# A two-layer decoder trunk on one core: the two token blocks pass each layer boundary one behind the other

## The chip, the cores and the metric

One core of one Trainium2 chip runs the whole program. TensorE multiplies, VectorE and ScalarE work on tiles, GpSimd and the sync engine (SP) mainly issue transfers; the engines run side by side, each through its own list in order, and wait for each other by semaphores. The metric is the device time of one execution in microseconds; the time shown is the median of the runs.

## What is computed

256 tokens of width 1024 go through two layers. Each layer is a gated merge of four token mixers, followed by a channel mixer (dense in layer 0, two of eight experts per token in layer 1), and a last normalisation:

```python
def rmsnorm(x, g):
    return x * rsqrt(mean(x * x, axis=-1) + 1e-6) * g

for layer in range(2):
    h = rmsnorm(x, ln_mix_g[layer])
    q, k, v, cb, cc, cx, p, u, sv, gates = split(h @ w_in[layer])
    branches = [attention(q, k, v, sinks), conv(cb, cc, cx), pool(p), u * (tril(sgu_w) @ sv + sgu_b)]
    merged = sum(sigmoid(gates[n]) * (branches[n] @ w_branch[n]) for n in range(4))
    x = x + merged @ w_out[layer]
    h = rmsnorm(x, ln_ffn_g[layer])
    x = x + (swiglu(h) if layer == 0 else moe_swiglu(h))
return rmsnorm(x, ln_final_g)
```

## The kernel before

The tokens are two blocks of 128 (`TB`), the width eight chunks of 128 (`DC`). Weights come in units of 128 x 2048 (1 MiB), loaded by SP into a ring of six slots (`RAW1`) in the order in which TensorE uses them; a unit's slot is loaded again once `unit_used` says that TensorE is done with it. Each product is made of three: ScalarE copies a unit into a rounded high part (`split_hi`, L331), VectorE subtracts to get the low part (`split_lo`, L339), both two units ahead (`ahead`), and `mm3` (its matmuls at L1249) multiplies high by high, high by low and low by high. The activations `h` are split the same way, into `h_hi` and `h_lo`.

A unit can be used in two ways. In `project` the weights stand still and both blocks stream past them (48 products of 256 columns, and the result is already turned). In the value units of the spatial-gating branch (`sv`, units 9 and 10 of a mixer), the gates, the output product and `down` a token block stands still and 512 columns of weights stream (24 products per block for two units).

At a layer boundary `update_x` (VectorE) adds the sum to `xs`, block 0 after `sum0_done`, block 1 after the last unit. `norm` follows, for both blocks in one: ScalarE squares each block with a running sum (L488) and takes the root (L491), VectorE takes the reciprocal with one correcting step (L787 and after), ScalarE scales block 0 and VectorE block 1 into `xn`. Then `turn_rows` (TensorE, L1287) turns the 16 pieces of 128 x 128 into the eight PSUM banks, ScalarE copies each chunk of 256 columns into `h_hi` (`turned_hi`, L467) and VectorE subtracts into `h_lo` (`turned_lo`, L770); the first `project` takes each chunk as it comes. TensorE has this order of work, which is written out by hand:

```python
                turn_rows(2 * layer)
                project(u0 + 0, bank[0][:, :], norm_no=2 * layer)
                project(u0 + 1, bank[1][:, :])
```

In a mixer 15 projection units are followed by 24 gate and branch units and four of the output product; attention, convolution, pooling and spatial gating are done between them on VectorE and ScalarE, with small products on TensorE (scores, `turn_probs`, `values`). The value units lie between the second block's scores and `turn_probs(1)`, the turning of that block's probabilities. The dense mixer has 11 slabs of 256 hidden columns: gate and up units projected, Silu on ScalarE, the product on VectorE, its split into `pair_hi` and `pair_lo`, and `down` into four banks. The router after layer 1's mixer has its own use of the turned rows; the experts' phase after it and the final normalisation are as they are in either kernel.

## Time and profile before

| | |
|---|---|
| median of the runs | 1537.81 us (3 runs, 1536.88 to 1538.62) |
| the profiled execution | 1537.93 us |
| its span, first to last instruction | 1536.4 us |
| TensorE busy | 1483.2 us |
| VectorE busy | 1099.9 us |
| ScalarE busy | 905.1 us |

Times are from the start of the span. The start is the first 16 us, mixer 0 runs to 275.8, the dense mixer to 472.3, mixer 1 to 738.5, the router to about 760, and the experts to the end. Matmuls are pipelined and their ends are modelled, so a matmul's listed duration is longer than the distance to the next one, and the distance is what counts. PEclk is the granted clock of TensorE: 1.00 is 2.4 GHz, 0.50 is 1.2 GHz.

### The profile page before, as it was taken

How to read it: one execution, taken by the hardware profiler on the slowest of the kernel's cores; microseconds unless marked ns; L12 is line 12 of the kernel's file. 1: busy time of each engine (PE TensorE's matmuls, PEld its weight loads, DVE VectorE, ACT ScalarE, POOL GpSimd, SP SyncE). 2: the span in 40 equal slices, each digit the busy share in tenths (PEclk: the TensorE clock that was granted, in tenths of full speed). 3: DMA queues.
4: the chain of work that ended last, by engine and by line, in shares of the span. 5: the costliest groups of instructions: out<-in, count | busy, mean ns of one | idle time of the engine just before them, and what ended most of it. 6: DMA issues, size and time to landing. Idle time of an engine off the chain costs nothing.

```text
span 1536.4 us, 21608 instructions
## 1 busy us (share of the span) xinstructions
PE 1483.2 (97%) x7850; PEld 1272.1 (83%) x7850; DVE 1099.9 (72%) x968; ACT 905.1 (59%) x871; POOL 36.2 (2%) x49
## 2 busy tenths in 40 slices
PE   6999999899998999999699999999999999999996
PEld 6998888899998998888678888888888888888884
DVE  5666656554445665655588888989888888888996
ACT  5445335543335444334477777778777777777774
POOL 0000000000000000000010000000000000000100
PEclk9999999999999999999699999999999999999999
DMA  7444547466664444544689999999999999999991
GB/s 285 168 152 178 199 164 260 146 226 208 214 220 150 165 159 169 213 164 173 252 320 410 388 391 366 399 367 390 385 365 400 365 392 383 368 392 361 400 358 41
DMA packets 61651, 426.52 MB, mean 278 GB/s; under 512 B 6880, under 2 KB 6880, under 8 KB 12448
## 3 DMA queue, kind: packets, MB, share of 16 engines
q1 hardware_dynamic: 55440, 402.99, 68.9%
q0 software_dynamic: 5872, 21.76, 3.6%
q10 hardware_dynamic: 288, 1.05, 0.2%
q8 instruction: 37, 0.61, 0.1%
q14 instruction: 14, 0.11, 0.0%
HBM read 411.61 MB, written 14.16 MB: 277 GB/s over the span
## 4 chain that ended last, share of the span: by engine, by line
PE 95%; DVE 2%; ACT 2%; issue 1%; DMA 0%; DVEq 0%; SPq 0%; ACTq 0%
PE bank L1249 92%; PE bank L1604 1%; PE bank L1287 1%; ACT merged L488 1%; PE bank L1558 0%; DVE w_lo_mix L339 0%; PE bank L1331 0%; DMA xs<-x 0%; ACT merged L467 0%; DVE xs L762 0%; ACT w_hi L331 0%; PE bank L1410 0%; DVE route L762 0%; DVE stat L762 0%; DVE w_lo_moe L339 0%
## 5 line engine op out<-in xcount | busy, mean ns | idle before, releaser
L339 DVE TENSOR_TENSOR w_lo_mix<-raw,w_hi 128x2048 fp32r<-128x2048 f32 (+1 forms) x287 | 597.9, 2108 | 218.1 <-ACT w_hi L331 218.0
L331 ACT ACTIVATE w_hi<-raw 128x2048 fp32r<-128x2048 f32 (+1 forms) x407 | 721.4, 1810 | 4.2 <-DMA raw<-stream 3.4
L1249 PE MATMUL bank<-w_hi,pair_hi 128*128 128x512 f32 x920 | 367.9, 400 | 0.0
L1249 PE MATMUL bank<-w_hi,pair_lo 128*128 128x512 f32 x920 | 360.2, 392 | 0.0
L339 DVE TENSOR_TENSOR w_lo_moe<-raw,w_hi 128x2048 fp32r<-128x2048 f32 x120 | 271.5, 2284 | 0.0
L1249 PE MATMUL bank<-w_lo_mix,pair_hi 128*128 128x512 f32 x604 | 236.2, 391 | 0.0
L1249 PE MATMUL bank<-h_hi,w_hi 128*128 128x256 f32 x768 | 219.9, 286 | 0.8 <-DVE h_lo L770 0.8
L1249 PE MATMUL bank<-h_lo,w_hi 128*128 128x256 f32 x768 | 218.5, 284 | 0.0
L1249 PE MATMUL bank<-h_hi,w_lo_mix 128*128 128x256 f32 x768 | 218.4, 284 | 0.0
L1249 PEld LDWEIGHTS bank<-w_hi,pair_lo 128*128 128x128 f32 x920 | 173.1, 188 | 37.0
L1249 PEld LDWEIGHTS bank<-w_hi,pair_hi 128*128 128x128 f32 x920 | 173.5, 189 | 32.7
L1249 PEld LDWEIGHTS bank<-h_hi,w_hi 128*128 128x128 f32 x768 | 148.8, 194 | 2.2 <-issue 1.6
L1249 PEld LDWEIGHTS bank<-h_lo,w_hi 128*128 128x128 f32 x768 | 148.7, 194 | 0.4
L1249 PEld LDWEIGHTS bank<-h_hi,w_lo_mix 128*128 128x128 f32 x768 | 148.5, 193 | 0.0
L1249 PE MATMUL bank<-w_hi,act_hi 128*128 128x512 f32 x352 | 137.2, 390 | 3.2 <-DVE act_lo L762 3.2
L1249 PE MATMUL bank<-w_hi,h_hi 128*128 128x512 f32 x352 | 139.4, 396 | 0.9
L1249 PE MATMUL bank<-w_hi,h_lo 128*128 128x512 f32 x352 | 137.2, 390 | 0.0
L1249 PE MATMUL bank<-w_lo_mix,h_hi 128*128 128x512 f32 x352 | 137.1, 390 | 0.0
L1249 PE MATMUL bank<-w_hi,act_lo 128*128 128x512 f32 x352 | 137.0, 389 | 0.0
L1249 PEld LDWEIGHTS bank<-w_lo_mix,pair_hi 128*128 128x128 f32 x604 | 114.2, 189 | 21.6
L1249 PE MATMUL bank<-w_lo_moe,pair_hi 128*128 128x512 f32 x316 | 123.2, 390 | 0.0
L467 ACT ACTIVATE act_hi<-bank 128x256 fp32r<-128x256 f32 x88 | 33.9, 385 | 132.7 <-PE bank L1604 132.7
(157 smaller groups left out, 1288.4 us busy)
## 6 DMA issues: line engine op xcount, KB each, us to landing
raw<-stream SPq DMA_DIRECT2D x383, 1024.0 KB, 5.3
slot_rows<-slot_buf POOLq DMA_DIRECT2D x14, 512.0 KB, 7.0
slot_buf<-slot_rows POOLq DMA_DIRECT2D x7, 512.0 KB, 8.4
y_rows<-merged POOLq DMA_DIRECT2D x7, 512.0 KB, 4.8
weights_small<-layer_weights POOLq DMA_DIRECT2D x2, 768.0 KB, 7.3
xs<-x SPq DMA_DIRECT2D x1, 1024.0 KB, 5.5
weights_small<-gains POOLq DMA_DIRECT2D x2, 512.0 KB, 7.2
out<-merged ACTq DMA_DIRECT2D x2, 512.0 KB, 2.7
```

The source lines that it names most:

```text
L331: last = nc.scalar.activation(w_hi[:, start:start + cols.stop - cols.start], raw_of(s)[:, cols], ACT.Copy)
L339: last = nc.vector.tensor_tensor(lo_of(s)[:, cols], raw_of(s)[:, cols], w_hi[:, start:start + cols.stop - cols.start].bitcast(F32), ALU.su ...
L467: return nc.scalar.activation(dst, src, ACT.Copy, scale=scale)
L488: last = nc.scalar.activation(xn[:, b, :], xs[:, b, :], ACT.Square, accum_out=stat[:, b:b + 1])
L1249: return nc.tensor.matmul(dst, lhs_t, rhs, start=start, stop=stop)
L1287: last = nc.tensor.transpose(bank[k][:, b * P:(b + 1) * P], xn[:, b, k * P:(k + 1) * P], ident)
L1604: last = nc.tensor.transpose(bank[2][:, f * P:(f + 1) * P], gate_flat[:, f * P:(f + 1) * P], ident)
```

## The change

The two blocks are normalised, turned and split each for itself. The last units of the output product and of `down` are reordered so that block 0's sum is complete before block 1's, and block 0's rows are turned inside the last unit's products for block 1 (`turn_x`). The first work of the next part is then done per block, with token blocks stationary: in a mixer the value units, which become its units 0 and 1 (the others move back by two, `source`), in the dense mixer the first slab (`slab0`), whose gate and up products come out with tokens in rows and are turned afterwards (`turn_slab0`). `norm` works on halves of 512 columns: squares per half, a correcting step in three operations instead of five, both scalings on ScalarE. The turned chunks of a block lie two to a bank, and VectorE waits for both copies of a bank. `xs` is loaded in two halves, the first ahead of everything, and SP's loads of the first stream are written out instead of looped. In the mixer `turn_probs(1)` and `values(1)` move back by one projection, and the spatial mixing, whose banks the scores also use, waits for VectorE to have read the scores (`neg_max_ready`). The router turns its rows as before, after all four halves. Left out below are the renamed semaphores, the shifted numbers of units and evacuations, and the final normalisation, which keeps its old form.

```diff
+        def source(s):
+            for layer in range(LAYERS):
+                u = s - mixer_base(layer)
+                if 0 <= u < 2:
+                    return s + SV_UNITS
+                if 2 <= u < SV_UNITS + 2:
+                    return s - 2
+            return s
+        def turned_x(i, k):
+            n = (4 if i == 1 else 0) + k // 2
+            return bank[n][:, k % 2 * P:(k % 2 + 1) * P]
...
-            sp.dma_start(vec[:, :], small).then_inc(vec_loaded, 16)
-            sp.dma_start(xs[:, :, :], x).then_inc(x_loaded, 16)
...
+            for b in range(TB):
+                sp.dma_start(xs[:, b, :], x[:, b, :]).then_inc(x_loaded[b], 16)
+                if b == 0:
+                    sp.dma_start(vec[:, :], small).then_inc(vec_loaded, 16)
+                sp.dma_start(raw[:, b, :], stream1[source(b)]).then_inc(landed1[b], 16)
+            for s in range(TB, UNITS1):
+                if s >= RAW1:
+                    sp.wait_ge(unit_used, s - RAW1 + 1)
+                sp.dma_start(raw[:, s % RAW1, :], stream1[source(s)]).then_inc(landed1[s % RAW1], 16)
...
+            def norm(i, b):
+                def half_of(a, half):
+                    return a[:, b, half * 512:half * 512 + 512]
+                n = TB * i + b
+                if i == 0 and b == 0:
+                    act.wait_ge(vec_loaded, 16)
+                if b == 0:
+                    nc.scalar.activation(stat[:, 72:73], ident[:, 0:1], ACT.Sqrt)
                 if i == 0:
...
+                    act.wait_ge(x_loaded[b], 16)
+                for half in range(2):
+                    if i:
+                        act.wait_ge(x_updated, 4 * (i - 1) + 2 * b + half + 1)
+                    col = 2 * b + half
+                    nc.scalar.activation(half_of(xn, half), half_of(xs, half), ACT.Square,
+                                         accum_out=stat[:, col:col + 1]).then_inc(squares_ready, 1)
+                act.wait_ge(variance_ready, n + 1)
+                nc.scalar.activation(stat[:, 8 + b:9 + b], stat[:, 6 + b:7 + b], ACT.Sqrt,
+                                     scale=-1.0).then_inc(root_ready, 1)
+                act.wait_ge(rstd_ready, n + 1)
+                for half in range(2):
+                    copy(half_of(xn, half), half_of(xs, half), stat[:, 12 + b:13 + b]).then_inc(xn_ready, 1)
+            def turned_hi(i, b, gain):
                 for k in range(DC):
-                    act.wait_ge(h_turned, DC * i + k + 1)
-                    copy(h_hi[:, k, :], bank[k][:, 0:T],
+                    act.wait_ge(x_turned, 4 * (TB * i + b) + k // 2 + 1)
+                    copy(h_hi[:, k, b * P:(b + 1) * P], turned_x(i, k),
                          vec[:, gain + k:gain + k + 1]).then_inc(h_hi_ready, 1)
...
+                def keep_sv(b):
+                    if b == 0:
+                        act.wait_ge(sv_done, layer + 1)
+                    else:
+                        act.wait_ge(unit_used, u0 + 2)
+                    copy(t3[:, b * 512:(b + 1) * 512], bank[4 + b][:, :]).then_inc(act_evac, 1)
+                norm(2 * layer, 0)
                 if layer == 0:
                     split_hi(act, 0)
-                turned_hi(2 * layer, V_MIX_G + DC * layer)
+                turned_hi(2 * layer, 0, V_MIX_G + DC * layer)
                 if layer == 0:
-                    for s in range(1, AHEAD):
-                        split_hi(act, s)
+                    split_hi(act, 1)
+                norm(2 * layer, 1)
+                turned_hi(2 * layer, 1, V_MIX_G + DC * layer)
                 ahead(u0 + 0)
+                keep_sv(0)
                 ahead(u0 + 1)
-                evac(0, qkv_s[:, 0:512], bank[0][:, :])
+                keep_sv(1)
...
+                def silu0(b):
+                    if b == 0:
+                        act.wait_ge(slab0_done, 1)
+                    else:
+                        act.wait_ge(unit_used, base + 2)
+                    nc.scalar.activation(gate_buf[:, 0, b * 256:(b + 1) * 256], bank[2 * b][:, 0:256],
+                                         ACT.Silu).then_inc(silu0_ready if b == 0 else silu_ready, 1)
+                for b in range(TB):
+                    norm(1, b)
+                    turned_hi(1, b, V_FFN_G)
+                silu0(0)
                 ahead(base)
                 ahead(base + 1)
...
+                silu0(1)
...
+                step(0, slab0=True)
+                step(1)
...
+            def norm(i, b):
+                n = TB * i + b
+                def col(c):
+                    return stat[:, c + b:c + b + 1]
+                dve.wait_ge(squares_ready, 2 * n + 1)
+                link(ts(col(4), stat[:, 2 * b:2 * b + 1], -4.0 / D, -4.0 * EPS, ALU.mult, ALU.add))
+                dve.wait_ge(squares_ready, 2 * n + 2)
+                ts(col(6), stat[:, 2 * b + 1:2 * b + 2], -4.0 / D, col(4), ALU.mult, ALU.add).then_inc(variance_ready, 1)
+                dve.wait_ge(variance_ready, n + 1)
+                dve.wait_ge(root_ready, n + 1)
+                link(nc.vector.reciprocal(col(10), col(8)))
+                link(ts(col(14), col(10), col(10), col(6), ALU.mult, ALU.mult))
+                stt(col(12), col(14), 3.0, col(10), ALU.add, ALU.mult).then_inc(rstd_ready, 1)
...
+            def turned_lo(i, b, gain):
                 for k in range(DC):
-                    dve.wait_ge(h_hi_ready, DC * i + k + 1)
-                    stt(h_lo[:, k, :], bank[k][:, 0:T],
-                        vec[:, gain + k:gain + k + 1], h_hi[:, k, :].bitcast(F32),
+                    dve.wait_ge(h_hi_ready, DC * (TB * i + b) + (k | 1) + 1)
+                    tokens = slice(b * P, (b + 1) * P)
+                    stt(h_lo[:, k, tokens], turned_x(i, k),
+                        vec[:, gain + k:gain + k + 1], h_hi[:, k, tokens].bitcast(F32),
                         ALU.mult, ALU.subtract).then_inc(h_lo_ready, 1)
...
+            def update_x(n, b, used, first_bank):
+                if b == 0:
+                    dve.wait_ge(sum0_done, n + 1)
+                else:
+                    dve.wait_ge(unit_used, used)
+                for half in range(2):
+                    part = xs[:, b, half * 512:half * 512 + 512]
+                    tt(part, part, bank[first_bank + 2 * b + half][:, :], ALU.add).then_inc(x_updated, 1)
...
+                for b in range(TB):
+                    if layer:
+                        update_x(2 * layer - 1, b, u0, 4)
+                    norm(2 * layer, b)
+                    if layer == 0:
+                        split_lo(dve, b)
+                    turned_lo(2 * layer, b, V_MIX_G + DC * layer)
+                for u in range(7):
...
+                for b in range(TB):
+                    update_x(0, b, base, 0)
+                    norm(1, b)
+                    turned_lo(1, b, V_FFN_G)
...
+                product0(0)
                 ahead(base)
                 ahead(base + 1)
-                product(0, 1, base + 2)
+                product0(1)
+                step(0, slab0=True)
+                step(1)
...
+            def turn_x(i, b):
+                if i == 0:
+                    pe.wait_ge(vec_loaded, 16)
                 for k in range(DC):
-                    for b in range(TB):
-                        last = nc.tensor.transpose(bank[k][:, b * P:(b + 1) * P], xn[:, b, k * P:(k + 1) * P], ident)
-                    last.then_inc(h_turned, 1)
-            def project(s, dst, tiles=2, norm_no=None, more=0):
+                    pe.wait_ge(xn_ready, 2 * (TB * i + b) + k // 4 + 1)
+                    last = nc.tensor.transpose(turned_x(i, k), xn[:, b, k * P:(k + 1) * P], ident)
+                    if k % 2:
+                        last.then_inc(x_turned, 1)
+            def await_h(i, b, k):
+                pe.wait_ge(h_lo_ready, DC * (TB * i + b) + k + 1)
...
+                def sv(b):
+                    for j in range(2):
+                        await_split(u0 + j)
+                        for kk in range(4):
+                            k = 4 * j + kk
+                            await_h(2 * layer, b, k)
+                            last = mm3(bank[4 + b][:, :], h_part(k, b * P, P),
+                                       weights(u0 + j, 0, slice(kk * 512, kk * 512 + 512)), k == 0, k == DC - 1)
+                        if b == TB - 1:
+                            last.then_inc(unit_used, 1)
+                    if b == 0:
+                        last.then_inc(sv_done, 1)
+                if layer == 0:
+                    turn_x(0, 0)
+                sv(0)
+                turn_x(2 * layer, 1)
+                sv(1)
+                project(u0 + 2, bank[0][:, :])
+                project(u0 + 3, bank[1][:, :])
...
+                dves(2)
                 dves(4)
                 project(u0 + 11, bank[2][:, :])
-                turn_probs(1)
-                acts(6)
                 pe.wait_ge(sgu_masked, layer + 1)
+                pe.wait_ge(neg_max_ready, TB * layer + 2)
                 for g in range(4):
                     for b in range(TB):
                         last = mm(bank[7 if g < 2 else 3][:, (g % 2) * T + b * P:(g % 2) * T + (b + 1) * P],
                                   t3[:, b * 512 + g * P:b * 512 + (g + 1) * P], sgu_wt[:, g, :], True, True)
                 last.then_inc(mixed_done, 1)
                 project(u0 + 12, bank[0][:, :])
+                turn_probs(1)
+                project(u0 + 13, bank[1][:, :])
...
+                acts(ACT_EVACS)
+                for j in range(2):
+                    out_product(j, 0)
+                    out_product(j, 1).then_inc(unit_used, 1)
                     if j == 0:
                         turn_merged(1)
+                out_product(2, 0)
+                out_product(3, 0).then_inc(sum0_done, 1)
+                out_product(2, 1).then_inc(unit_used, 1)
+                out_product(3, 1, (0,))
+                if layer == 0:
+                    turn_x(1, 0)
+                out_product(3, 1, (1,)).then_inc(unit_used, 1)
...
+                def slab0(b):
+                    await_split(base)
+                    await_split(base + 1)
+                    for k in range(DC):
+                        await_h(1, b, k)
+                        last = mm3(bank[2 * b][:, :].rearrange("p (j c) -> p j c", j=2), h_part(k, b * P, P),
+                                   two_units(base, k), k == 0, k == DC - 1)
+                    return last
+                def turn_slab0():
+                    pe.wait_ge(act0_ready, 1)
+                    pe.wait_ge(act_ready, 1)
+                    for b in range(TB):
+                        for f in range(2):
+                            last = nc.tensor.transpose(bank[0][:, f * T + b * P:f * T + (b + 1) * P],
+                                                       gate_buf[:, 0, b * 256 + f * P:b * 256 + (f + 1) * P], ident)
+                    last.then_inc(slab0_turned, 1)
...
+                slab0(0).then_inc(slab0_done, 1)
+                turn_x(1, 1)
+                slab0(1).then_inc(unit_used, 2)
+                step(0)
+                step(1)
...
+                pe.wait_ge(act_ready, SLABS - 2)
+                project(late + 5, bank[0][:, :])
+                project(late + 6, bank[2][:, :])
+                down(late + 7, 1, SLABS - 1, 0)
+                down(late + 8, 0, SLABS, 0, complete=True).then_inc(sum0_done, 1)
+                down(late + 7, 1, SLABS - 1, 1).then_inc(unit_used, 1)
+                down(late + 8, 0, SLABS, 1, complete=True, parts=(0,))
+                turn_x(2, 0)
+                down(late + 8, 0, SLABS, 1, complete=True, parts=(1,)).then_inc(unit_used, 1)
```

## Rows read from the trace of the kernel before

**Rows 1.** The page, busy time, share of the span and instructions of each engine.

```profile
PE 1483.2 (97%) x7850; PEld 1272.1 (83%) x7850; DVE 1099.9 (72%) x968; ACT 905.1 (59%) x871; POOL 36.2 (2%) x49
```

**Rows 2.** Waits of TensorE: engine, line <- releaser: us, times, longest.

```profile
PE bank L1287 <- ACT merged L467: 15.9, 3, 5.3
PE bank L1287 <- DVE merged L766: 12.0, 1, 12.0
```

**Rows 3.** Chain of waits at the first boundary: start us, us, what.

```profile
258.35 0.87 PE bank L1410 x8
259.23 16.53 PE bank L1249 x72
...
275.78 1.30 DVE xs L762 x2
...
281.02 3.65 PE bank L1287 x16
```

**Rows 4.** Stretches: us, PE, PEld, DVE, ACT, POOL busy, PEclk, DMA, GB/s.

```profile
472.30:474.30 2.00, 0.00 (x0) 0.00 (x0) 1.28 (x2) 0.65 (x1) 0.00 (x0) 0.99 0.37 74
474.30:477.50 3.20, 0.00 (x0) 0.00 (x0) 1.74 (x7) 1.86 (x4) 0.00 (x0) 0.50 0.67 282
477.50:480.90 3.40, 3.32 (x17) 3.35 (x17) 2.11 (x5) 2.62 (x7) 0.00 (x0) 0.50 0.00 0
...
284.30:286.40 2.10, 2.10 (x12) 2.10 (x11) 1.41 (x4) 2.10 (x4) 0.00 (x0) 0.50 0.00 0
```

**Rows 5.** Timeline of ScalarE, start and second boundary: start us, us, instruction, idle before.

```profile
6.98 1.06 ACT L488 ACTIVATE merged<-xs 128x1024 f32<-128x1024 f32 x1 [2.85 <-DMA xs<-x]
...
13.56 3.01 ACT L467 ACTIVATE h_hi<-bank,vec 128x256 fp32r<-128x256 f32 x8
...
24.20 0.60 ACT L467 ACTIVATE raw<-bank 128x512 f32<-128x512 f32 x1 [2.23 <-PE bank L1249]
...
29.96 0.60 ACT L467 ACTIVATE raw<-bank 128x512 f32<-128x512 f32 x1 [3.36 <-PE bank L1249]
...
492.77 0.60 ACT L467 ACTIVATE raw<-bank 128x512 f32<-128x512 f32 x1 [3.36 <-PE bank L1249]
```

**Rows 6.** Lines by form: instruction, count, busy us, mean ns, idle before it.

```profile
L331 ACT ACTIVATE w_hi<-raw 128x2048 fp32r<-128x2048 f32 x359 | 674.3, 1911 | 4.2 <-DMA raw<-stream 3.4
L339 DVE TENSOR_TENSOR w_lo_mix<-raw,w_hi 128x2048 fp32r<-128x2048 f32 x239 | 542.0, 2286 | 218.1 <-ACT w_hi L331 218.0
...
L762 DVE TENSOR_TENSOR xs<-xs,bank 128x512 f32<-128x512 f32 x16 | 10.2, 684 | 15.7 <-PE bank L1249 15.7
L770 DVE SCALAR_TENSOR_TENSOR h_lo<-bank,vec,h_hi 128x256 fp32r<-128x256 f32 x24 | 10.2, 482 | 3.4 <-ACT h_hi L467 3.4
```

**Rows 7.** Timeline of ScalarE and VectorE at the first boundary.

```profile
277.10 1.06 ACT L488 ACTIVATE merged<-xs 128x1024 f32<-128x1024 f32 x1 [1.57 <-DVE xs L762]
278.06 0.19 ACT L488 ACTIVATION_READ_ACCUMULATOR merged<-xs 128x1 f32 x1
...
278.79 0.17 DVE L787 RECIPROCAL stat<-stat 128x2 f32<-128x2 f32 x1 [0.34 <-ACT stat L491]
...
279.78 1.15 ACT L467 ACTIVATE merged<-xs,stat 128x1024 f32<-128x1024 f32 x1 [1.09 <-DVE stat L762]
...
297.16 0.69 DVE L762 TENSOR_TENSOR gate_buf<-gate_buf,bank 128x512 f32<-128x512 f32 x1 [5.65 <-PE bank L1249]
```

**Rows 8.** Timeline of ScalarE before the second boundary.

```profile
464.68 1.28 ACT L479 ACT_TABLE_LOAD   x1
465.98 0.20 ACT L479 ACTIVATE stat<-vec 128x1 f32<-128x1 f32 x1
```

**Rows 9.** Timeline of VectorE, second attention block of mixer 0.

```profile
75.88 2.48 DVE L770 SCALAR_TENSOR_TENSOR raw<-bank,vec 128x512 f32<-128x512 f32 x4 [1.33 <-PE bank L1249]
...
85.81 2.29 DVE L762 TENSOR_TENSOR raw<-raw,stat 128x2048 f32<-128x2048 f32 x1
```

**Rows 10.** The page, DMA issues: KB each, median us to landing.

```profile
raw<-stream SPq DMA_DIRECT2D x383, 1024.0 KB, 5.3
```

349 lines of the change are left out of this document (151 added, 198 removed).

## The prediction

> **What bounds the kernel now.** I read the engine shares first: TensorE is busy for 97% of the span [rows 1]. Then its waits: 27.9 us of them end at line 1287, the transposes of `turn_rows`, in four pieces, 12.0 us at the start and three of 5.3 us at the layer boundaries [rows 2]. Inside the mixers, the dense mixer and the experts its matmuls follow each other. So the change can win at these four places only, and can lose elsewhere. Then the chain over one boundary [rows 3]: the output product ends at 275.76, VectorE adds block 1's sum to `xs`, and TensorE's first transpose starts at 281.02; one block's path is what TensorE waits for, as block 0's is long done. Then the granted clock over the next boundary, where the same gap lies [rows 4]: full for the first 2.0 us of idleness, half after that, and still half for 3.4 us of work (at the first boundary also in 284.3 to 286.4, 5.4 us after work began). A gap is therefore paid twice. The 16 transposes take 3.65 us [rows 3], where 8 at full clock take 0.87 [rows 3].
>
> The profiled execution took 1537.93 us (span 1536.4 and 1.5 around it); the median shown is 1537.81, 0.12 below, so a saving counted in the trace is taken off either alike.
>
> **Prices.** A product with a token block stationary streams 512 columns: 72 in 16.53 us are 0.2296 each [rows 3]. A projected unit takes 5.76 (29.96 less 24.20) [rows 5], two take 11.52; two units with token blocks stationary take 48 x 0.2296 = 11.02. ScalarE pays per column (1.911 - 0.60) / 1536 = 0.85 ns [rows 5, 6], VectorE (2.286 - 0.684) / 1536 = 1.04 ns [rows 6]. Eight scaled copies of 256 columns took 3.01 us, 0.38 each [rows 5]; 128 columns less are 0.11 less, 0.27. A scaled copy of this size out of PSUM is nowhere in the trace. From below its price is 0.27, from above 0.38 (no saving at all); I take 0.27, nearest to ScalarE's own price per column. VectorE's subtraction of 0.48 [rows 6] becomes 0.35.
>
> **From mixer 0 to the dense mixer** (times from the end of block 0's last product, where `sum0_done` now fires). TensorE still has `out_product(2, 1)` and half of (3, 1), 18 products, 4.13 us. Meanwhile VectorE adds two halves, 0.65 apart [rows 3], done at 1.34; ScalarE squares the second half from 1.38 (0.96 for 1024 columns [rows 7], 0.53 for 512), reads the sum in 0.19 [rows 7] until 2.10; the small step and the root bring the reciprocal to 2.63 (278.79 less the 278.25 at which the readout ended [rows 7]); three linked steps at 0.20, where five took 0.99 [rows 7], end at 3.23. ScalarE now scales both halves (before, it shared the blocks with VectorE): 1.15 less 0.43 is 0.72 [rows 7], 0.62 apart, ready at 3.95 and 4.57. So `turn_x(1, 0)` starts four transposes at 4.13 and the other four at 4.6: 0.1 lost. The last six products end at 6.43. ScalarE's eight chunk copies run 4.57 to 6.72, VectorE's subtractions to 7.35; `slab0(0)` needs them in order and starts at 6.43 without a wait. It takes 24 x 0.2296 = 5.51, to 11.94.
>
> Block 1's sum is ready at 6.5, but VectorE is in order: `update_x(0, 1)` is queued behind `turned_lo(1, 0)` and starts at 7.3. The same chain of 4.53 brings its rows to 11.83, 0.1 before TensorE is free: the cover just fits. Transposes to 12.81, the first chunk's two parts at 13.3: TensorE waits 0.5. `slab0(1)` ends at 18.8. Here comes a **new wait**: units base+2 and base+3 are split only after block 1's chunk copies, where before two projections (11.5 us) hid them. ScalarE: copies to 14.4, the table for Silu 1.30, `silu0(0)` 0.3, split 1.91 [rows 6]; then VectorE 2.29 [rows 6]: 20.2, so `project(base + 2)` waits 1.4. Everything else of the step is queued behind that wait on TensorE, and nobody else waits for it. `turn_slab0` adds four transposes, 0.44. From the end of the output product (5.51) to the third dense unit this makes 20.2 + 0.16 (the tail of the last product, an estimate) + 0.44 - 5.51 = 15.3. Before: 297.16 [rows 7] less 275.76 = 21.4. **Gain 6.1**. Bounds: with chunk copies at 0.38 each block's chain grows by 0.9, nothing covers it, and the gain is 4.4; with both new waits gone it is 8.
>
> The table load: the row has 1.28 us for it, and the next activation starts 0.02 after it [rows 8], so I take 1.30. The Trainium skill, "ScalarE: Activation LUTs", section "What ACT_TABLE_LOAD costs", adds about 1.38 us of drain to each switch of tables; by that the wait would be an estimated 2.8 us and the time 1.4 longer. The trace does not agree with it in the one place shown; what a longer switch would do is in rival 2.
>
> **From the dense mixer to mixer 1.** `down` now ends block 0's sum 5.51 us before block 1's, with the same 4.13 us of products ahead of `turn_x(2, 0)`. The slab's last `pair_lo` must come 2.75 us after the last projection instead of 5.5; product, copy and subtraction are three steps of 512 columns at 0.6 to 0.7 [rows 5, 6], about 2.1, so this costs nothing; if that cover were short, each us is one lost. Same chain to `sv(1)`'s end at 18.8 + 0.16. No table load: split of unit u0+2 by ScalarE from 14.4 to 16.3, VectorE to 18.6, hidden. After the sum: 18.96 - 5.51 = 13.45. Before, two units were done at 492.77 [rows 5], 20.4 after 472.3 [rows 4]. The two done first are now the value units, which had token blocks stationary anyway, so 11.52 - 11.02 = 0.5 is only left for later. **Gain 6.5**; bounds 5.1 and 7.
>
> **From mixer 1 to the router.** All four halves are awaited before one transpose, so nothing passes here; the chain of block 1 alone shortens from 5.3 to 4.57 + 0.04. **Gain 0.7**; bounds 0.5 and 1.2.
>
> **The start.** The squares wait for x, which lands at 6.98 behind 0.31 MB of `vec`, 1.36 MB in all [rows 5]. Half of x and `vec` are 0.83 MB; I estimate them landed 1.5 us earlier, at 5.4. Both halves squared and read by 6.8, the small steps to 7.95, scaled by 9.3 (the prices above); split of the first unit to 11.0, chunk copies to 13.1, low part to 13.3, first subtraction 13.7: `sv(0)` starts. But VectorE has block 1's norm ahead of the second unit's low part, and ScalarE has that unit's split ahead of block 1's squares: split 13.4 to 15.3 (its load landed by then, an estimate from the bytes ahead of it), squares to 16.5, small steps to 17.6, low part to 19.9. `sv(0)` stops half way until then, ends at 22.65, block 1 is turned by 23.5, its first chunk split by 24.0, and `sv(1)` ends at 29.6, against 29.96 for two units before [rows 5]; less the same 0.5: **a loss of 0.2 to 0.3**. On SP's queue block 1's half of x has moved behind the first unit. Bounds: a loss of 3.5 if the clock is low in the second half of `sv(0)` and in `turn_x(0, 1)`, a gain of 1.
>
> **Inside the mixers** the units are the same, two places earlier or later. The value product (11.02) no longer lies between the second block's scores and `turn_probs(1)`. After the scores, at 75.88, VectorE's four passes are 2.48 and the maximum over 2048 columns about as long as its other pass over them, 2.29 [rows 9], so with the small steps the maxima come 5.3 after the scores, and the spatial mixing, which now waits for them, stands behind one projection (5.76); the normalised probabilities are ready at 88.10, 12.2 after the scores [rows 9], and the cover is now two projections and the mixing's eight small products, 5.76 + 0.9 + 5.76 = 12.4. I cost both waits at nothing, with a slack of 0.2 in each layer.
>
> **Sum.** 6.1 + 6.5 + 0.7 - 0.3 = 13.0 us; 1537.93 - 13.0 = 1524.9 in the profile, 1524.8 as a median.
>
> **Rivals.** (1) The pieces of 128 columns cost as much as those of 256. ScalarE's chain per block grows by 0.9, and as the cover of 5.51 fits with 0.1 to spare, block 1's turn, the split and `sv(1)` all come later: 4.4 + 5.1 + 0.7 - 1 = 9.2, 1528.6. For it: VectorE now waits for two chunks at a time. Against: the price per column. (2) The clock. The new wait of 1.4 us is below the 2.0 us after which the clock fell [rows 4]; with the 0.5 wait and small delays it may come over it. So it would if the switch of tables took 0.7 us more here than its row. Half rate for 3.4 to 5.4 us costs 1.7 to 2.7, with the longer wait 2.4 to 3.4: 1527 to 1528. (3) The waits fit better than I count (landings, small steps): 1521. (4) **The other side**: the second softmax takes the place of the removed waits. ScalarE splits unit u0+13 directly before `exps(1)`; if that unit's load had not landed and took its 5.3 us [rows 10] and the split 1.9 there, probabilities would come 7.2 us late in each layer, `turn_probs(1)` and the second half of the units behind it on TensorE: 14.4 us, 1539.2, slower than before. It decides from about 6.7 us late per layer. Against: that slot is free three projections (17 us) earlier. (5) The blocks do not pass: `turn_x(., 0)` sits inside a product on TensorE, so a late block 0 stops the product behind it, us for us; 4 us late at two boundaries, with the clock lost, gives 1536.
>
> **How the numbers follow.** Forecast 0.60, (1) 0.15, (2) 0.10, (3) 0.05, (5) 0.05, (4) 0.05. A measurement of this kernel tells about 0.2% from no change, so 1534.7 is the edge of faster: forecast, (1), (2) and (3) make 0.90, (5) 0.05 within, (4) 0.05 slower. The range takes in (1), (2) and (3) and the start's bound beside one of them: 1520.0 to 1531.0.
>
> **What would show it.** Idle TensorE before the transposes falls from 5.3 to about 0.1 (block 0) and at most 0.6 (block 1) at two boundaries and to 4.6 at the router; the clock stays full there; `project(base + 2)` waits 1.4 us for VectorE's low part; `sv(0)` stops half way at the start; `turn_probs(1)` waits less than 0.3. It is wrong if the chunk copies come 0.38 apart, if block 1's adds start later than 1 us after its sum, if the clock halves at a boundary, or if the mixers show a new wait.

## The result, and the profile after

The changed kernel takes 1531.25 us as a median (five runs, 1530.04 to 1532.74) against 1537.81: 0.9958 of the time before, 95% interval 0.9944 to 0.9973. That is 6.6 us less, where 13.0 were forecast, and 0.25 us above the range. The profiled execution took 1531.25 us, its span is 1528.6.

The page's line on TensorE, and then its waits (engine, line, releaser: us in total, times, longest):

```profile
PE 1480.4 (97%) x7806; PEld 1264.9 (83%) x7806; DVE 1102.9 (72%) x1005; ACT 916.2 (60%) x928; POOL 36.3 (2%) x49
```

```profile
PE bank L1374 <- ACT merged L484: 11.1, 3, 10.1
PE bank L1337 <- DVE h_lo L824: 5.0, 4, 3.4
PE bank L1661 <- ACT merged L484: 4.9, 1, 4.9
...
PE bank L1337 <- DVE w_lo_mix L345: 1.3, 1, 1.3
PE bank L1337 <- issue: 1.2, 1, 1.2
```

Of the 27.9 us before [rows 2], 16.0 are left: 10.1 at the start, 1.0 at the two passed boundaries together, 4.9 at the router. New are 1.3 for a low part (the third dense unit) and 1.2 in the middle of the first value product. The wait for `h_lo` has grown from 0.8 us (once, at the start) to 5.0: 3.4 ahead of the first value product and three of 0.5, each ahead of block 1's first product, at the start and at both boundaries. These waits together fell from 28.7 to 23.5 us; at the start alone they rose from 12.8 to 15.3. The granted clock, half at a boundary before [rows 4], is now full. Windows at the first boundary, ahead of and behind block 0's transposes and around block 1's, and at the second ahead of block 0's (us; PE, PEld, DVE, ACT, POOL busy; PEclk; DMA share; GB/s):

```profile
274.40:277.40 3.00, 2.15 (x11) 1.46 (x9) 1.01 (x6) 1.84 (x7) 0.00 (x0) 1.00 0.33 93
277.40:280.80 3.40, 3.40 (x19) 2.80 (x20) 2.31 (x9) 2.60 (x9) 0.50 (x1) 1.00 0.54 227
284.00:287.00 3.00, 2.46 (x16) 1.97 (x15) 0.64 (x3) 2.62 (x8) 0.00 (x0) 1.00 0.72 284
...
466.40:468.50 2.10, 1.99 (x9) 1.31 (x7) 0.81 (x4) 0.94 (x4) 0.00 (x0) 1.00 0.37 47
```

The chain of work over the first boundary, which answers to [rows 3]:

```profile
260.52 0.89 PE bank L1506 x8
...
264.35 8.90 DVE w_lo_mix L345 x4
273.25 0.61 DVE xs L816
...
277.35 1.27 PE bank L1374 x8
278.62 6.82 PE bank L1337 x30
285.44 0.23 PE bank L1374 x2
...
287.89 1.28 ACT L670
...
289.18 0.38 ACT gate_buf L670
289.57 1.81 ACT w_hi L337
...
291.40 2.30 DVE w_lo_mix L345
...
293.84 5.99 PE bank L1337 x48
```

Three things are to be seen. Products run between the transposes of the two blocks, as meant. Block 0's adds come out of four weight splits of VectorE, not out of a product of TensorE. And the third dense unit (293.84) comes out of table load, Silu, high part and low part in a row.

To say where the time went I use three marks: the transposes of the second half of the merged branches in mixer 0 (258.35 in [rows 3]; the timeline has it 0.16 earlier, and all numbers below are the timeline's), VectorE's low part of the last dense slab, and the transposes in mixer 1. Timeline of the kernel after, TensorE and VectorE:

```profile
260.36 1.03 PE L1506 MATMUL bank<-vec,merged 128*128 128x128 f32 x8
460.34 0.69 DVE L816 TENSOR_TENSOR pair_lo<-gate_buf,pair_hi 128x512 fp32r<-128x512 f32 x1 [0.70 <-ACT pair_hi L484]
712.60 1.03 PE L1506 MATMUL bank<-vec,merged 128*128 128x128 f32 x8
```

| stretch | before | after | gain | forecast |
|---|---|---|---|---|
| start and mixer 0, to mark 1 | 258.19 | 260.36 | -2.17 | -0.3 |
| to mark 2 (dense boundary) | 204.70 | 199.98 | 4.72 | 6.1 |
| to mark 3 (boundary to mixer 1) | 258.03 | 252.26 | 5.77 | 6.5 |
| to the end (router, experts) | 815.48 | 816.00 | -0.52 | 0.7 |
| outside the span | 1.53 | 2.65 | -1.12 | 0 |

### The profile page after: what moved, and what is told of

Its sections match the earlier page's. It is cut to its first block, busy times and chain, and to the rows that moved or that the text cites. A ratio compares the mean times of both kernels' runs of the same rounds, so it can differ in the third digit from the quotient of the medians.

```text
span 1528.6 us, 21267 instructions
## 1 busy us (share of the span) xinstructions
PE 1480.4 (97%) x7806; PEld 1264.9 (83%) x7806; DVE 1102.9 (72%) x1005; ACT 916.2 (60%) x928; POOL 36.3 (2%) x49
## 4 chain that ended last, share of the span: by engine, by line
PE 94%; DVE 3%; ACT 2%; issue 1%; DMA 1%; DVEq 0%; SPq 0%; ACTq 0%
PE bank L1337 91%; DVE w_lo_mix L345 1%; PE bank L1746 1%; ACT w_hi L337 1%; DMA raw<-stream 1%; PE bank L1700 0%; PE bank L1419 0%; ACT merged L517 0%; ACT h_hi L484 0%; PE bank L1661 0%; PE bank L1506 0%; DVE xs L816 0%; PE bank L1374 0%; DVE route L816 0%; ACT merged L484 0%
## 5 line engine op out<-in xcount | busy, mean ns | idle before, releaser
L1337 PE MATMUL bank<-h_hi,w_hi 128*128 128x256 f32 x736 | 209.6, 285 | 1.3 <-DVE w_lo_mix L345 1.3
L1337 PE MATMUL bank<-h_lo,w_hi 128*128 128x256 f32 x736 | 208.2, 283 | 0.0
L1337 PE MATMUL bank<-h_hi,w_lo_mix 128*128 128x256 f32 x736 | 208.2, 283 | 0.0
L1337 PE MATMUL bank<-w_hi,h_hi 128*128 128x512 f32 x368 | 146.6, 398 | 7.1 <-DVE h_lo L824 5.0
L1337 PE MATMUL bank<-w_lo_mix,h_hi 128*128 128x512 f32 x368 | 144.2, 392 | 0.0
L1337 PE MATMUL bank<-w_hi,h_lo 128*128 128x512 f32 x368 | 144.1, 391 | 0.0
L1337 PEld LDWEIGHTS bank<-h_hi,w_hi 128*128 128x128 f32 x736 | 141.1, 192 | 3.3 <-ACT w_hi L337 1.7
L1337 PEld LDWEIGHTS bank<-h_lo,w_hi 128*128 128x128 f32 x736 | 141.2, 192 | 0.4
L1337 PEld LDWEIGHTS bank<-h_hi,w_lo_mix 128*128 128x128 f32 x736 | 141.2, 192 | 0.0
```

The source lines that it names most:

```text
L1337: return nc.tensor.matmul(dst, lhs_t, rhs, start=start, stop=stop)
```

## The experiments

Distances between the marks repeat well: wherever an edit didn't touch the two boundaries, mark 1 to mark 3 came out at 452.18 to 452.29 us in eight executions (452.24 in the one above). Single executions are therefore read by their marks. Mark 1 itself scatters more: five executions with the changed kernel's start have it at 260.33 to 260.75, so a gain at the start of less than about 0.4 us can't be told from none. Expectations that name 260.52 and 458.95 mean the first mark as the chain of waits has it, and the product of the last slab, 1.39 ahead of mark 2.

**Is it the passing?** `late_sum` takes the passing away and leaves the blocks separate: block 0's adds wait for the whole product, and its transposes stand behind that product (`down` is changed in the same way as the output product below).

```diff
-                if b == 0:
-                    dve.wait_ge(sum0_done, n + 1)
-                else:
-                    dve.wait_ge(unit_used, used)
+                dve.wait_ge(unit_used, used)
...
-                out_product(3, 1, (0,))
-                if layer == 0:
-                    turn_x(1, 0)
-                out_product(3, 1, (1,)).then_inc(unit_used, 1)
+                out_product(3, 1).then_inc(unit_used, 1)
+                if layer == 0:
+                    turn_x(1, 0)
...
```

> Undoes one half of the change: the sum of block 0 is taken only when the whole output product has ended, and its transposes stand behind that product; norms, transposes and first units still go block by block. Theory (what is gained is block 0's chain of about 4.7 us, which lies beside block 1's product): TensorE stands idle 4.5 to 5.5 us at the start of the dense layer and again at the start of mixer 1, the distance between the marks 260.52 and 458.95 grows from 198.43 by 4.5 to 5.5 us, the one between 458.95 and 712.76 from 253.81 by as much, and the span becomes 1538 to 1540. Rival (most of the gain comes from starting the first units block by block): each distance grows by at most 2.5 us, span at most 1534.

The two distances became 206.01 and 258.89 (marks at 260.33, 466.34 and 725.23): 6.03 and 6.63 more than in the changed kernel, and more than before the change. So at these two boundaries the passing is the whole gain; units started block by block without it lose. It cost more than expected because the exposed chain is paid twice, as [rows 4] had it: TensorE waits 4.2 us, and then works at half clock. The span is 1544.9, beyond the expected 1540, because 3.7 us of it were lost behind mark 3 as well (819.67): at the router, too, block 0's adds now come late, and TensorE waits 8.8 us instead of 4.9. The kernel before already took block 0's adds early there, so these 3.7 us are no part of the change's gain. Its windows at the first boundary (columns as above) and its transposes there:

```profile
277.90:279.90 2.00, 0.00 (x0) 0.00 (x0) 1.44 (x3) 1.26 (x4) 0.53 (x1) 1.00 1.01 393
279.90:282.10 2.20, 0.00 (x0) 0.00 (x0) 0.81 (x4) 1.04 (x4) 0.00 (x0) 0.73 1.02 276
282.10:285.50 3.40, 3.39 (x12) 2.82 (x13) 2.01 (x8) 2.74 (x9) 0.00 (x0) 0.50 0.57 227
```

```profile
282.11 1.97 PE L1371 MATMUL bank<-vec,merged 128*128 128x128 f32 x8 [4.23 <-ACT merged L484]
```

**The dense boundary, block 0's side.** `early_split` makes one of the four splits in an earlier pause of ScalarE and VectorE (the same move on both).

```diff
-                merged_lo(1)
-                for u in range(MIX_UNITS - OUT_UNITS, MIX_UNITS):
+                ahead(u0 + MIX_UNITS - OUT_UNITS)
+                merged_lo(1)
+                for u in range(MIX_UNITS - OUT_UNITS + 1, MIX_UNITS):
```

> Only the end of both mixers: one of the four weight splits that stand between the last low part of the merged branches and block 0's sum is made ahead of the copies and low parts of the merged branches' second half, in time in which ScalarE is idle for 7.9 and VectorE for 4.0 us. Theory (block 0's adds at the dense boundary start 0.75 us late because VectorE still has splits): the adds start as soon as the sum is there, TensorE's idle time before block 0's transposes falls from 0.85 to 0.1 to 0.2 us, and the distance between the turns of the merged branches of the two mixers (260.36 to 712.60, 452.24) becomes 451.4 to 451.7. Rival (block 1's part of the boundary, or the wait of the second slab's product, sets the pace, and takes back what block 0 wins): idle time falls, the distance stays at 452.1 or above.

VectorE's adds and TensorE's transposes in its timeline:

```profile
272.39 1.28 DVE L817 TENSOR_TENSOR xs<-xs,bank 128x512 f32<-128x512 f32 x2 [1.27 <-PE bank L1339]
276.59 1.27 PE L1376 MATMUL bank<-vec,merged 128*128 128x128 f32 x8 [0.15 <-ACT merged L484]
```

The adds now wait for TensorE, the idle time is 0.15, and mark 1 to mark 3 is 451.35 (260.43 to 711.78): 0.89 less, 0.81 of it by mark 2 (199.17). So VectorE's queue was what held block 0's adds.

**The dense boundary, the third unit.** `d_split` puts one split ahead of the first Silu, on VectorE ahead of its product.

```diff
-                silu0(0)
                 ahead(base)
+                silu0(0)
                 ahead(base + 1)
```

> Only at the start of the dense layer: ScalarE splits unit base+2 ahead of block 0's first silu (and its table load) instead of behind both, and VectorE makes the low part ahead of block 0's product. Theory (the wait of 1.28 us of the second slab's product is the table load, the silu and the split in a row): the wait shrinks to 0.3 us or less, and the end of the last slab's up product (458.95) comes 1.0 to 1.3 us earlier against the mark at mixer 0's end (260.52): 197.1 to 197.4 us between the two instead of 198.43. Rival (the pace behind it is set by something else, and the time is given back at the turn of slab 0 or in the loop): the wait shrinks, the distance stays above 198.0.

ScalarE's timeline there:

```profile
288.14 1.96 ACT L337 ACTIVATE w_hi<-raw 128x2048 fp32r<-128x2048 f32 x1
290.12 1.28 ACT L670 ACT_TABLE_LOAD   x1
291.42 0.39 ACT L670 ACTIVATE gate_buf<-bank 128x256 f32<-128x256 f32 x1
```

The wait is gone from TensorE's waits, and mark 1 to mark 2 is 198.47 (260.75 to 459.22), 1.51 less: a little more than the 1.28 of the wait (where the other 0.2 come from isn't shown), and none was given back. Mark 2 to mark 3 stayed (252.24).

**The start.** Six small edits. ScalarE and TensorE of the changed kernel at the start, timeline:

```profile
6.42 0.20 ACT L510 ACTIVATE stat<-vec 128x1 f32<-128x1 f32 x1 [4.08 <-DMA vec<-small]
...
9.21 1.33 ACT L484 ACTIVATE merged<-xs,stat 128x512 f32<-128x512 f32 x2 [0.80 <-DVE stat L824]
10.79 1.91 ACT L337 ACTIVATE w_hi<-raw 128x2048 fp32r<-128x2048 f32 x1 [0.25 <-DMA raw<-stream]
```

```profile
15.43 0.77 PE L1337 MATMUL bank<-w_hi,h_hi 128*128 128x512 f32 x1 [3.42 <-DVE h_lo L824]
...
18.56 0.63 PE L1337 MATMUL bank<-w_lo_mix,h_hi 128*128 128x512 f32 x1
18.98 0.51 PE L1337 MATMUL bank<-w_hi,h_lo 128*128 128x512 f32 x1
19.34 0.39 PE L1337 MATMUL bank<-w_hi,h_hi 128*128 128x512 f32 x1
...
21.41 0.47 PE L1337 MATMUL bank<-w_hi,h_hi 128*128 128x512 f32 x1 [1.22 <-issue]
```

`s_order` loads the vectors ahead of block 0's half of x.

```diff
-                sp.dma_start(xs[:, b, :], x[:, b, :]).then_inc(x_loaded[b], 16)
                 if b == 0:
                     sp.dma_start(vec[:, :], small).then_inc(vec_loaded, 16)
+                sp.dma_start(xs[:, b, :], x[:, b, :]).then_inc(x_loaded[b], 16)
```

> Only the order of the first two loads: the vectors are loaded ahead of block 0's half of x, as in the kernel before; x stays in halves. Theory (the order of the loads made the start late): vectors land near 3.9 us instead of 6.4, ScalarE's first squares start 1 to 2 us earlier than 6.5, but ScalarE's split of weight unit 0 still waits for its load at 10.8, so block 0's value product starts at 15.4 as now and the mark at 260.52 moves by less than 0.3 us. Rival (block 0's norm is what holds the first product): the value product starts 1.5 us earlier and the mark at 260.52 comes at about 259.0.

The vectors landed by 3.97, the half of x by 6.42, the first unit by 11.29; the value product started at 15.93, mark 1 came at 260.87, both 0.5 later than in the changed kernel, where no change was expected: ScalarE's split waited for the unit, which came later in this execution. Whichever of vectors and half of x is second lands at 6.42.

`s_vec` keeps the changed kernel's order and takes the vectors out of ScalarE's first wait; that wait now stands behind the split of unit 0.

```diff
-                    nc.scalar.activation(stat[:, 72:73], ident[:, 0:1], ACT.Sqrt)
+                    nc.scalar.activation(stat[:, 72:73], xs[:, 0, 0:1], ACT.Sqrt, scale=0.0)
```

> Only at the start: ScalarE's first activation reads block 0's rows instead of the vectors, so that its squares wait for block 0's half of x alone (landed at about 5.5 us) and not for the vectors (6.4). Theory (two things hold the first product, each of them hidden behind the other: the vectors hold the norm, the load of weight unit 0 at 10.8 us holds its split): the squares start near 5.5 and the first transposes near 9.1 instead of 10.07, but the split of unit 0 still starts at 10.8 to 11.0, block 0's value product starts at 15.3 to 15.5 as now, and the mark at 260.36 moves by less than 0.3 us. Rival (the norm alone is what is late): the value product starts near 14.4 and the mark comes 0.8 to 1.1 us earlier.

ScalarE there, and what released it:

```profile
5.48 0.20 ACT L510 ACTIVATE stat<-xs 128x1 f32<-128x1 f32 x1 [3.15 <-DMA xs<-x]
...
11.04 1.91 ACT L337 ACTIVATE w_hi<-raw 128x2048 fp32r<-128x2048 f32 x1 [1.43 <-DMA raw<-stream]
```

The norm is 0.9 us earlier and the unit's split waits all the longer; value product at 15.68, mark 1 at 260.58. Nothing won, as the theory had it.

`s_small` holds back GpSimd's load of the small weights until unit 1 has landed.

```diff
+            pool.wait_ge(landed1[1], 16)
             pool.dma_start(weights_small[:, :], layer_weights[0]).then_inc(small_loaded, 16)
```

> Only at the start: GpSimd issues the load of the small weights (768 KB, needed some 70 us later) after weight unit 1 has landed instead of at 1.59 us, beside x and the first unit. Theory (the loads ahead of the first product share the bandwidth with a load that nobody needs yet): block 0's half of x and the vectors land near 5.5 us instead of 6.4, weight unit 0 near 9.2 instead of 10.8, block 0's value product starts at 14.0 to 14.5 instead of 15.43, and the transposes of the second half of the merged branches of mixer 0 (260.36 on the timeline of the changed kernel) come 0.8 to 1.4 us earlier. Rival (a fixed latency, or another order within the queue, sets the landing): the first landings stay within 0.3 us, the mark within 0.4.

Vectors and x stayed (6.40), so on these the rival was right; the first unit was there by 10.43, when ScalarE came to it. Value product at 15.05, 0.38 earlier, mark 1 at 259.93: 0.43 won, no more than mark 1's own scatter and less than expected.

`s_both` is the two together.

> The one before together with the late load of the small weights, which alone brought the first value product 0.38 us forward (15.05). Theory (both together free it): the split of unit 0 starts at 9.4 to 9.6, the value product at 14.0 to 14.3, and the mark at 260.36 comes 1.2 to 1.5 us earlier, more than the sum of the two alone. Rival (the low clock of TensorE at its first work, or block 1's norm, takes it back): the value product starts as early, the mark comes less than 0.7 us earlier.

The split started at 9.64 and the product at 14.26; mark 1 came at 259.17, 1.19 earlier (the two alone: 0.43 and none). This is well outside mark 1's scatter. So two things hold the first product, vectors and first unit, each behind the other.

`s_low` makes unit 1's low part ahead of block 1's norm on VectorE.

```diff
-                    norm(2 * layer, b)
-                    if layer == 0:
-                        split_lo(dve, b)
+                    if layer == 0 and b == 1:
+                        split_lo(dve, 1)
+                    norm(2 * layer, b)
+                    if layer == 0 and b == 0:
+                        split_lo(dve, 0)
```

> Only at the start, on VectorE: the low part of weight unit 1 is made ahead of the steps of block 1's norm instead of behind them. Theory (VectorE's order is what stops the first value unit half way): the stop of 1.2 us in front of the second half of the first block's value product goes, block 1's transposes and its value product follow 1.2 to 1.8 us earlier (value product of block 1 ends at 29.5 to 30.1 us instead of 31.34), and the transposes of the second half of the merged branches of mixer 0 (260.52 in the changed kernel) come at 258.7 to 259.3; everything behind shifts by the same, span about 1527. Rival (ScalarE's queue, loads, or a later wait sets the pace in mixer 0): the stop goes or shrinks, but the mark at 260.52 moves by less than 0.4 us.

The stop went, mark 1 came at 259.40: 0.96 won, less than expected. In this execution the first 11 products ran at half rate, until 20.34, in the changed kernel's the first eight, until 18.98.

`s_mid` turns block 1 inside the first value product, with block 1's rows scaled by VectorE and its squares ahead of the split of unit 1.

```diff
+                        if layer == 0 and b == 0 and j == 1:
+                            await_h(0, 0, DC - 1)
+                            turn_x(0, 1)
                         await_split(u0 + j)
```

> Only the start's order: ScalarE squares block 1 ahead of the split of unit 1, VectorE scales block 1's rows in place of ScalarE, and TensorE turns block 1 between the two halves of block 0's value product, where it waits for unit 1's low part anyway. Theory (the start is lost in the order of block 1's norm, turn and chunk copies against unit 1's split): block 0's value product starts at 15.4 as now, its stop holds the eight transposes, block 1's value product ends at 28.6 to 29.4 us instead of 31.34, and the mark at 260.36 comes 1.9 to 2.7 us earlier. Rival (low clock of TensorE until some time after its first work, whatever the order): products stay at half rate for longer, and the mark comes 0.5 to 1.2 us earlier.

Block 1's value product ended at 30.27, mark 1 came at 259.28: 1.08 won. That is the rival's size, but not by its mechanism: the half rate ended at 19.55, one product later. ScalarE's split of unit 1 now stood behind the root, which waited for VectorE, and started at 17.69 instead of 14.60, so the second half of the first product still began only at 22.01.

**Time outside the span.** `sp_loop` brings back loops for the units whose order didn't change.

```diff
+                with sp.Fori(first, last) as i:
+                    for s in range(RAW1):
+                        sp.wait_ge(unit_used, (i - 1) * RAW1 + (s + 1))
+                        sp.dma_start(raw[:, s, :], stream1[i * RAW1 + s]).then_inc(landed1[s], 16)
```

> Only SyncE's program: the loads of the units whose order the change leaves alone are issued from loops again, as in the kernel before; the unrolled loop stays only for the units that change places. Theory (the longer program costs time outside the span: 1.5 us before, 1.7 to 2.7 in the runs of the changed kernel): marks in the trace are unchanged within 0.3 us, the time outside the span falls to about 1.5 in every run, and the median is 0.5 to 1 us below the changed kernel's. Rival (the time outside the span scatters for another reason): it stays between 1.5 and 2.7, and the median is the changed kernel's within 0.5 us.

The median was 1530.58 (0.9951 of the time before, 0.9938 to 0.9963), and 1.73 to 2.70 us lay outside the span in six runs. The theory fell. In the kernel before it is 1.46 to 1.55 in all 15 executions whose span is known, in the changed kernel's five 1.74 to 2.73; what sets it stays open.

**All together.** `combo` joins `s_vec`, `s_small`, `early_split`, `d_split`, `sp_loop` and the turn of block 1 inside the first product, this time with the split of unit 1 between block 1's squares and its root. `combo_r` also turns block 0's rows at the router while block 1's norm runs:

```diff
-                for n in range(2 * TB):
-                    pe.wait_ge(xn_ready, 2 * TB * 3 + n + 1)
+                for k in (0, 1, 4, 5, 6, 7, 2, 3):
+                    if k == 2:
+                        pe.wait_ge(x_updated, X_BEFORE)
+                    turn(0, k)
                 for k in range(DC):
-                    for b in range(TB):
+                    turn(1, k).then_inc(h_turned, 1)
```

> All that the single runs won, together, and two more things at the start: ScalarE doesn't wait for the vectors before its first squares, and the split of unit 1 stands between block 1's squares and its root, so that ScalarE's copies of block 1 and VectorE's low part of unit 1 lie beside each other; with the turn of block 1 inside the first value product, the late load of the small weights, the split of unit base+2 ahead of the first silu, the early split at the mixers' ends, and loops for the loads on SyncE. Theory (losses of the change are places in the queues and independent of each other): the transposes of the second half of the merged branches of mixer 0 come at 257.7 to 258.8 us, 450.0 to 449.5 later those of mixer 1, and 815.4 later (or 818 where the clock stays low after the router's transposes) the end: span about 1523.5 and time about 1525. Rival (they cover each other): the distance between the two marks is 450.7 or more, the first mark 259.3 or more, the time 1527 or more.

> The one before, and in addition at the router block 0's rows are turned right behind the last output product, while block 1's norm runs, so that eight transposes instead of sixteen stand behind TensorE's idle time. Theory (the 3.65 us of sixteen transposes at half clock lie on the path): the router's copies start 1.5 to 1.9 us earlier after the mark of mixer 1's merged branches, and the time is 1.5 to 2.5 us below the one before. Rival (ScalarE's eight copies set the pace behind the first transposes, and the clock stays low longer): the time is within 0.7 us of the one before.

`combo`: 1526.41 us, 0.9912 of the time before (0.9899 to 0.9926). Marks at 256.69, 454.36 and 706.53: the boundaries add as expected (449.84), and mark 1 came 1.0 us ahead of the earliest that was expected (0.3 in `combo_r`). Its time is 1.4 above the expected one; behind mark 3 the span took 818.27, the longer of the two cases named. The spans of its five runs are 1522.0 and 1522.6 in two, 1524.4 to 1524.8 in three. `combo_r`: 1523.79, 0.990 (0.9885 to 0.9914); marks 257.40 and 707.27, 815.33 to the end. TensorE at its router:

```profile
724.48 0.81 PE L1682 MATMUL bank<-vec,merged 128*128 128x128 f32 x6
726.02 0.44 PE L1682 MATMUL bank<-vec,merged 128*128 128x128 f32 x2 [0.72 <-DVE xs L834]
728.87 1.73 PE L1682 MATMUL bank<-vec,merged 128*128 128x128 f32 x8 [2.41 <-ACT merged L500]
730.39 3.42 PE L1356 MATMUL bank<-vec,gate_buf 128*128 128x8 f32 x16
```

The router's products start 23.12 after mark 3 instead of 25.73 (732.26 less 706.53), 2.6 earlier: 1.9 from eight transposes fewer, 0.7 because the first of block 1's start on the first half of its rows. ScalarE's copies start only 0.9 earlier (22.06 after mark 3 instead of 22.99), less than expected. The clock stayed low through the small products in both profiles (3.42 us for sixteen), so the two compare; the shorter two runs of `combo` are as fast as `combo_r`'s four (spans 1521.5 to 1522.6), and what the turn is worth in that case isn't shown.

## Why the prediction was right or wrong

**Right**: the four places at which time could be won or lost. Mixer 0 shows no wait of TensorE between 30 and 262 us, nor does mixer 1 between 484 and 730, so rival (4) fell. The eight chunk copies take 2.17 us, 0.27 each as taken from below, so rival (1) fell. The clock stayed full at both boundaries, and the Silu followed its table load at once (287.89 plus 1.28, 289.18), so rival (2) fell. The drain that the Trainium skill, "ScalarE: Activation LUTs", section "What ACT_TABLE_LOAD costs", adds to each switch isn't in this trace either. The blocks do pass, so rival (5) fell. The new wait of 1.4 us for the third dense unit came, with 1.28. From the start of block 0's adds on, the order of the steps was as worked out, and its transposes followed after 4.19 us at the second boundary (464.36 to 468.55) and 4.20 in `early_split`, where 4.13 were forecast. But 4.13 was the length of the products ahead on TensorE, with the rows ready at 3.95; now the rows come last, and TensorE waits about 0.15 for them.

**The start, 1.9 us of the miss.** The failed step is "I estimate them landed 1.5 us earlier, at 5.4", and the split of the first unit that followed at 9.3 without a look at that unit's load. Half of x does land at 5.48 (`s_vec`), but the vectors at 6.42, and ScalarE's first instruction waits for them; and the first unit lands at 10.79 (before the change its split came at 11.76, behind the norms of both blocks, and found it there). Bytes ahead of a transfer were the wrong measure here: 0.83 MB landed at 6.42, 1.36 MB before at 6.98 [rows 5]. Everything behind came 1.7 us later than written (`sv(0)` starts at 15.43 instead of 13.7, `sv(1)` ends at 31.34 instead of 29.6), the stop half way included. The sum had one more thing wrong, and by luck it cost nothing: it took the first twelve products at 0.23 each, and the first eight came about 0.43 apart, but TensorE would only have waited longer in the stop that follows. `s_both` gets 1.19 of the loss back.

**The dense boundary, 1.4 us.** The failed step is "VectorE adds two halves, ... done at 1.34" from the end of the sum. VectorE is in order, and four splits of 2.23 us stood ahead until 273.25; I had counted what stands ahead of block 1's adds and not of block 0's. `early_split` gets 0.81 back. The rest is the path behind the adds, taken apart in the next paragraph: `slab0(1)` ended at 292.56 (293.84 less the wait of 1.28), 19.4 after block 0's adds began, where 18.8 were forecast.

**The second boundary, 0.7 us**, is mostly that path alone. The failed step is the row of small terms from the adds to the end of `sv(1)`, 18.8 in the sum. Against the adds' start, `sv(0)` began at 6.69 instead of 6.43, `sv(1)` at 13.70 instead of 13.3 and ended at 19.27 instead of 18.8. No single term is at fault: block 0's first half of rows was scaled at 4.14 instead of 3.95; the eight transposes and the six products behind them took 2.50 instead of 2.30; from block 1's transposes to the first product of `sv(1)` it was 1.57 instead of 1.36. Three linked steps were taken at 0.20 each, and the middle one takes 0.27, which is 0.07 of it. The units left for later cost 0.6, not 0.5.

**The router, 1.2 us.** The wait fell from 5.3 to 4.9 instead of 4.6, by such small steps again. The term that failed is the time behind the wait, which was taken as unchanged: it is set by when the clock comes back (below). In the kernel before it was back for the router's sixteen small products, which take 1.92 us there:

```profile
747.19 1.92 PE L1249 MATMUL bank<-vec,gate_buf 128*128 128x8 f32 x16
```

Of the ten profiled executions that share the changed kernel's router (all but `late_sum`, `combo` and `combo_r`), the clock came back for these products in five, and mark 3 to the end took 815.3 to 815.5 us in four (`s_low`, `s_order`, `d_split`, `sp_loop`) and 816.0 in the profile above; it didn't in the other five, which took 817.7 to 818.4. Like with like, against 815.48 before, about 0.1 us of gain is what can be claimed.

**Outside the span, 1.1 us** in the profiled execution: the sum put it at nothing, and its cause stays open.

## What to carry to other kernels

When work is moved up to start as soon as its input is there, list for every engine what stands in its queue ahead of it at that moment, for the first block as for the second, and every load that its first instruction waits for; a stall that hides behind another is only seen when the first is gone. Passing pays twice, for the chain and for the clock, and the test of it is to keep all else and delay the first block's sum.

## What the runs showed that was not expected

Behind the router's 4.9 us of idle TensorE the clock comes back in some executions during the sixteen small products (and falls again in the next pause, to stay low for some 20 us) and in others only some 25 us later, in programs that are the same from there on. Windows of `s_low` and of `s_small`, transposes and small products (columns as above):

```profile
734.05:737.38 3.33, 3.33 (x16) 3.33 (x17) 1.12 (x1) 2.63 (x7) 0.00 (x0) 0.52 1.02 431
737.38:739.23 1.85, 1.85 (x20) 1.85 (x18) 0.10 (x1) 1.85 (x4) 0.00 (x0) 1.00 1.01 425
```

```profile
734.62:738.06 3.44, 3.44 (x17) 3.44 (x17) 1.11 (x1) 2.75 (x7) 0.00 (x0) 0.50 1.03 436
738.06:741.48 3.42, 3.42 (x18) 3.42 (x18) 1.73 (x2) 3.40 (x5) 0.00 (x0) 0.50 1.00 417
```

The stretch behind mark 3 is 815.3 us in the first and 817.9 in the second. The changed kernel's five spans fall into 1528.3 to 1528.6 and 1530.3, mean clock 0.989 and 0.986. And at the start, products of 512 columns come 0.43 us apart at first and 0.23 later, with the granted clock given as 1.00 in that window; the number of products 0.43 us apart was 8 to 12 in executions of nearly the same start. Four more at 0.20 each are 0.8 us where nothing hides them, as in `s_low`; in the changed kernel the stop half way hides them (from the first product to the end of `sv(1)` 15.91 us with 8 of them, 15.96 in `late_sum` with 11). The Trainium skill, "TensorE: Matmul & The Clock Gate", Part 1: The HAM clock gate, says that the number of slow products at a kernel's start differs from run to run; these runs agree.
